# Two low parts of the next expert's weights, moved on the vector engine from before the output bias to after it

### Which function is being tuned?

```python
gu = lax.ragged_dot(xs, w_gu, group_sizes) + b_gu[sorted_e]       # w_gu: 32 x 1024 x 2048
gate = jnp.minimum(gu[:, ::2], SWIGLU_LIMIT)
up = jnp.clip(gu[:, 1::2], -SWIGLU_LIMIT, SWIGLU_LIMIT)
act = (up + 1.0) * (gate * jax.nn.sigmoid(SWIGLU_ALPHA * gate))
y = lax.ragged_dot(act.astype(w_down.dtype), w_down, group_sizes) + b_down[sorted_e]   # w_down: 32 x 1024 x 1024
```

### What does the change do?

The low parts of units 12 and 13 leave the end of the last tile, where they stood before `take_y`, and are made at the head of the next expert's first tile, after `take_y`, ahead of units 14 and 15. In that first tile `gates` of chunk 0 now stands before the low part of unit 16. The prologue makes units 4 to 11 in place of 4 to 13. The scalar engine, the loads and the tensor engine keep their order.

```diff
             def first(i, g):
-                low(i, 14)
-                low(i, 15)
+                for m in range(FIRST_LOWS, 16):
+                    low(i, m)
+                gates(i, g, 0)
                 low(i, 16)
-                gates(i, g, 0)
                 low(i, 17)
                 swiglu(i, g, 0)
...
                 low(n, 11)
                 a_low(g, 2)
-                low(n, 12)
-                low(n, 13)
                 take_y(e, g)
...
-            for m in range(4, 14):
+            for m in range(4, FIRST_LOWS):
                 low(0, m)
...
+FIRST_LOWS = 12
```

### What does the profiler show before the change?

How to read it: one execution, slowest core, us unless ns; L and a number is a source line. 1 busy time by engine, 2 the same in 40 slices (tenths; PEclk the granted TensorE clock), 3 DMA queues, 4 the chain that set the end, 5 groups by cost and what they waited for, 6 DMA issues and landing times. The chain is left out here.

```text
span 5180.1 us, 79665 instructions
## 1 busy us (share of the span) xinstructions
PE 4944.9 (95%) x25109; PEld 3380.2 (65%) x25110; DVE 3505.3 (68%) x6916; ACT 2426.8 (47%) x3847; POOL 954.1 (18%) x1237
## 2 busy tenths in 40 slices
PE   7999999799999999999999999989999899999899
PEld 4666666466666666666666666656666677777466
DVE  5545445578787878777777787775557666666277
ACT  4222222445454545555555555533333567777254
POOL 0000000121212221111111111211010099600000
PEclk9999999899999999999999999999999999999999
DMA  8767777656564657777777777744442500000333
GB/s 278 257 232 252 240 251 236 244 174 212 161 221 160 218 172 237 239 229 234 236 235 234 245 242 240 241 168 140 141 145 89 184 6 7 7 9 7 139 117 105
DMA packets 435343, 930.40 MB, mean 180 GB/s; under 512 B 69264, under 2 KB 85584, under 8 KB 434384
## 3 DMA queue, kind: packets, MB, share of 16 engines
q1 hardware_dynamic: 364256, 766.79, 44.4%
q10 hardware_dynamic: 35328, 87.57, 5.1%
q0 software_dynamic: 35584, 73.72, 4.6%
HBM read 777.36 MB, written 152.67 MB: 180 GB/s over the span
## 5 line engine op out<-in xcount | busy, mean ns | idle before, releaser
L1353 ACT ACTIVATE w_hi<-stage 128x1024 fp32r<-128x1024 f32 (+1 forms) x800 | 797.8, 1017 | 624.1 <-PE GU L1155 353.0
L1513 DVE TENSOR_TENSOR w_lo_gate<-stage,w_hi 128x1024 bf16<-128x1024 f32 (+1 forms) x800 | 927.1, 1175 | 139.2 <-ACT w_hi L1353 80.9
L1152 PE MATMUL GU<-w_hi,x_hl 128*128 128x512 f32 x2048 | 855.9, 418 | 24.2 <-DVE x_hl L1518 19.7
L1153 PE MATMUL GU<-w_hi,x_hl 128*128 128x512 f32 x2048 | 803.1, 392 | 0.0
L1308 POOL DMA_INDIRECT h<-hn,ids x304 | 306.7, 1009 | 1438.3 <-DVE x_hl L1518 1331.7
L1152 PE MATMUL Y<-w_hi,a_hl 128*128 128x512 f32 x1024 | 459.1, 448 | 42.4 <-DVE a_hl L1528 42.4
L1155 PE MATMUL GU<-w_lo_gate,x_bf 128*128 128x512 bf16 x2048 | 498.0, 381 | 0.0
L1152 PEld LDWEIGHTS GU<-w_hi,x_hl 128*128 128x128 f32 x2048 | 386.7, 189 | 130.5 <-issue 25.2
L1153 PEld LDWEIGHTS GU<-w_hi,x_hl 128*128 128x128 f32 x2048 | 386.9, 189 | 78.9
L1153 PE MATMUL Y<-w_hi,a_hl 128*128 128x512 f32 x1024 | 403.2, 394 | 0.0
L1359 ACT ACTIVATE h<-pre 128x256 f32<-128x256 f32 (+1 forms) x304 | 132.0, 434 | 464.8 <-DVE pre L1545 279.8
(11 more groups left out here) (657 smaller groups left out, 9907.0 us busy)
## 6 DMA issues: line engine op xcount, KB each, us to landing
stage<-in_expert_w_gate_up_dram SPq DMA_DIRECT2D x512, 512.0 KB, 5.0
stage<-in_expert_w_down_dram SPq DMA_DIRECT2D x224, 512.0 KB, 7.2
stage<-w_in_lo SPq DMA_DIRECT2D x150, 512.0 KB, 5.2
stage<-in_w_out_dram SPq DMA_DIRECT2D x67, 512.0 KB, 4.4
expert_rows<-zero_y SPq DMA_DIRECT2D x64, 512.0 KB, 6.7
stage<-w_out_rows SPq DMA_DIRECT2D x64, 512.0 KB, 4.4
b_gu<-in_expert_b_gate_up_dram ACTq DMA_DIRECT2D x128, 256.0 KB, 4.8
expert_rows<-h ACTq DMA_DIRECT2D x64, 512.0 KB, 4.1
```

Source lines behind the costliest of these rows:

```text
L1152: pe.matmul(out, high(k), w_high(k), start=(k == first), stop=False)
L1153: pe.matmul(out, low(k), w_high(k), start=False, stop=False)
L1353: act.activation(w_hi[:, c, ks, :], staged, ACT.Copy).then_inc(s["hi_done"], 1)
L1513: dve.tensor_tensor(w_lo[:, c, ks, :], staged, w_hi[:, c, ks, :], ALU.subtract).then_inc(s["lo_done"], 1)
```

### What were the times without the change?

| what | value |
|---|---|
| time, median of three runs (lowest to highest) | 5181.77 us (5178.63 to 5181.9) |
| the profiled execution's own time | 5181.73 us |
| its span | 5180.1 us |
| granted clock of TensorE, share of full speed | 0.985 |
| PE busy | 4944.9 us (95%) |
| DVE (vector) busy | 3505.3 us (68%) |
| ACT (scalar) busy | 2426.8 us (47%) |
| low parts of the expert weights, DVE | 800 instructions, 927.1 us |
| high parts of the expert weights, ACT | 800 instructions, 797.8 us |

### Faster or slower?

The kernel now needs 0.52% more time.

| | before | after |
|---|---|---|
| time, median (lowest to highest) | 5181.77 us (5178.63 to 5184.3) | 5206.41 us (5205.69 to 5212.95) |
| span of the profiled execution | 5180.1 us | 5204.7 us |
| granted clock of TensorE | 0.985 | 0.984 |

The kernel became slower by 24.6 us; the ratio is 1.0052, 95% interval 1.0037 to 1.0066.

What follows compares the result with a forecast made beforehand. The tensor engine was taken to set the expert stage's time; nothing is removed and the bias gains zero, while later loads cost about 0.2 us at each of 31 changes of expert, 6 us in all: 5188 us, between 5176 and 5214.

Steps and rivals of the forecast that it cites:

- within 0.2%: Whole kernel: time changes by no more than 0.2%, chance 0.47; slower by over 0.2% had 0.41, faster 0.12.
- The output bias gets no earlier: Change of expert: 2.36 us of low parts only filled a gap; the bias still waited 0.77 us, so gain zero.
- The first gates come earlier: Expert's first tile: first gates come about 1.2 us earlier, which nothing on the path asks for.
- The waits for the last part of the split activation stay: Tensor engine, expert stage: 42.4 us in 31 waits stay, since they end before the moved instructions run.
- What is lost is lead of the loads: First tile: units 17 and 18 released some 4.3 us later, units 19 and 20 some 2.3 us later.
- 0.2 us for each of 31 changes of expert: Changes of expert: loss left after 2 us of slack takes nearly all the lateness; 6 us in all.
- the lateness from unit 19: First tile: ACT's wait for unit 19 moves from 2472.49 to about 2474.8, third swiglu from 2480.78 towards 2483.
- The forecast's 2 us of lead: First tile: third swiglu ended at 2480.78, tensor engine needs it at about 2482.75; this slack takes nearly all the lateness.
- Earlier gates shorten the late chains: Behind the 13.4 us of transpose waits: strongest way to a faster kernel, up to 12 us go, 5170 us.

### Why was the prediction right in its direction and range, and too small in its size?

The forecast was 5188 us, between 5176 and 5214 us, and the kernel took 5206.4 us. The upper part of the range has no sum of its own, and the highest of the three chances, 0.47, stood on "within 0.2%"; the loss was 0.5%, an outcome that was given 0.41. That the range held is in part luck.

The main cause of the 24.6 us is that the loads of the weight units 17 and 18 start some 4 us later, since the two moved low parts free their staging buffers later. The load of unit 17 then lands 5.0 us later (median): 4.3 us by its start and 0.8 us by a longer flight, beside two other transfers of 512 KB, the store of the last tile's rows and the load of the next output bias. With the load of that bias moved out of their way, and the change as it is, the kernel took 5189.2 us, against 5183.9 us of the kernel before in the same series. The late start is shown from both sides. The kernel before with only these two loads held back took 5213.7 us. The kernel after with these two loads let go early took 5182.5 us; it leaves the corrections of units 12 and 13 out, with the same instructions at the same place. The two unaltered kernels took 5181.8 and 5206.4 us.

- The output bias gets no earlier, so nothing is gained there: right. In the change of expert that was looked at it waited 0.77 us for the tensor engine before and 3.11 us after. The moved low parts had filled a gap, and the gap is now empty.
- The first gates come earlier, and nothing on the path asks for it: right. With this reordering of the gates and unit 16 alone the kernel took 5181.5 us.
- The waits for the last part of the split activation stay: right for those that were there, all in last tiles (42.4 us before, 42.5 us after). But 22 new ones, 7.3 us, came in the first tiles.
- What is lost is lead of the loads: right, and it was the mechanism. Two more low parts in the first tile as such cost nothing.
- The size was wrong: 0.2 us for each of 31 changes of expert, 6 us in all. The rows give 0.94 us on average for each first tile, 29 us in all, and the middle tiles gave 7 us back. The forecast took the lateness from unit 19, whose buffer is freed 2.3 us later. That path costs nothing by itself: with units 17 and 18 let go early, the load of unit 19 still started 2.3 us later and the first tiles took 33.48 us, as before. The chain was held by unit 17, which was freed about 4 us later. Its high part went from 5.7 to 10.0 us after the output bias (medians), the tanh of the first chunk stands behind it in the scalar engine's order, and the low part of unit 17 stands in front of the step that takes this tanh.
- The forecast's 2 us of lead: about right, by a wrong reading. It took 2482.75 as the end of the fourth chunk. That is where the vector engine began to wait for it; the chunk's last matmul row ends at 2482.98. But the transposes start at 2482.82, since matmul rows overlap, and so the lead was 2.04 us. In the tile looked at, the third activated chunk ended 2.6 us later in place of the forecast's 2.3 us or so. Past the lead the cost grows quickly: with the third tanh at 17.8 us after the output bias (median, unit 13 alone moved) the first tiles kept their 33.48 us within 0.01 us, at 18.5 us (the bias load moved away) they took 0.2 us more, and at 19.9 us (the change) 0.94 us more.
- A wait also cost more than its row says. In that tile the tensor engine's idle rows add up to 0.77 us, and its work was 1.22 us later behind them; over the 31 first tiles the named waits are 17.5 us and the tiles grew by 29 us. The forecast counted one wait, for the transposes; the split activation behind it was late as well.
- Earlier gates shorten the late chains, which was the forecast's way to a faster kernel: it came out neither so nor for that reason. Middle tiles did lose 0.6 us each, 7 us in all, but also with the loads alone held back (20.02 us) and not with the gates alone moved (20.50 us). In the kernel before, the first tanh of a middle tile waited for the store of the previous rows (9.55 us of idle time in one of them). The twelve stores in question landed in 3.8 us (median), with the change in 2.9 us, with the loads alone held back in 3.0 us and with them let go early in 3.8 us again. So this gain comes with the late loads too; why these stores then land sooner was not isolated.

The DMA engines were busy there. The kernel before, in the 15 us behind an output bias (busy tenths of the DMA engines and GB/s, 40 slices):

```profile
DMA  9779999999888999999999999999999999999997
GB/s 273 262 295 366 339 350 350 311 289 295 153 158 180 202 295 333 426 421 410 404 410 431 410 431 410 382 410 371 388 415 393 404 339 371 350 399 336 263 274 197
```

They were busy nine tenths or more in 34 of the 40 slices and never below seven tenths, and moved between 153 and 431 GB/s. The Trainium skill, on the page "DMA: Bandwidth & Descriptors", section "Specifications", gives 435 GB/s as the ceiling of the fabric that the 16 engines share; the trace agrees in so far as no slice here exceeds it. Its section "Queues, rings and completion order" says that each DMA engine takes turns between the queues that have work for it. By that rule a load of 512 KB that starts beside a store and a bias of 512 KB each on another engine's queue lands later, though nothing stands before it in its own queue. The kernel with the change and the bias moved away agrees: there such loads landed in 6.3 us and not 7.9 us.

### What carries over to other kernels?

An instruction that frees a staging buffer is the start of a transfer. Before it is moved into "free" time elsewhere, look up which load its completion lets go, what else is in the DMA queues when that load will now start, and which engine's program order stands behind the data. A gap before a wait that can't get shorter is the best place for such an instruction. And loss is not linear in what is moved: one unit later cost nothing measurable, two cost 25 us, because the lead of about 2 us was used up. When several loads become late together, cost the first of them that an engine's order holds on to: here unit 17, and not the unit that already showed a wait.

### What did the runs show of the hardware that was not expected?

- The same transfer landed in half the time when less was in flight with it. The 512 KB store of a last tile's rows took 7.2 us (median) in the kernel before, where the loads of units 17 and 18 had started ahead of it. It took 3.5 us with the change and 3.7 us with these two loads alone held back, where they start behind it, and 6.7 us with them let go early.
- Taking one 512 KB transfer out of the stretch took 1.6 us off the median of the down map's loads with the change (7.9 to 6.3 us), and nothing off it without the change (7.2 us both times).
- A short wait of the tensor engine delays it by more than the idle time in its row: 1.22 us for 0.77 us in one first tile. Matmul rows without a wait between them overlap (0.38 us long, started 0.22 us apart), and a wait loses that overlap as well.
